# A decoder layer on one core: where the first token block's 128 expert dot products are taken

## The chip, the core and the metric

The kernel runs on one core of one Trainium2 chip. The metric is the device time of one execution in microseconds (us), from the first to the last instruction of the core and what lies around it. Six names of engines appear: PE (TensorE matmul; PEld is its weight load), DVE (VectorE), ACT (ScalarE), POOL (GpSimd, which also issues the gathers by index) and SP (SyncE, which issues most plain DMAs).

## What is computed

One decoder layer on 1024 tokens of width 1024. All branches read `x`; three of them (dilated attention, a gated recurrence, attention into a memory) are mixed by gates, and a product-key expert layer follows:

```python
proj = x @ w_in                       # q/k/v of attention | recurrence | memory q | 3 x 1024 gate columns
branches = [attention(proj), recurrence(proj), memory_attention(proj, mem)]
mix = sum_g sigmoid(gate_g + b_gate_g) * (branch_g @ w_branch[g])
h = LN(alpha * x + mix @ w_out)
q = h @ w_peer_q                      # 8 heads x 2 halves of 128
# per token and head: top 16 of 128 x 128 keys by two top-16 searches -> 128 experts idx, softmax gate
act = gelu(einsum('td,ted->te', h, u_tab[idx]))
out = LN(alpha * h + einsum('te,ted->td', gate * act, v_tab[idx]))
```

What matters here is the line of `act`: each token has 128 chosen rows of `peer_u`, and each row is dotted with the token's `h`. All of it is float32.

## The kernel before

The tokens are worked in two halves of 512. Each half goes through the same stages, and `cross` (a drain and a semaphore that PE, ACT and DVE all wait on) closes each of them:

- the head loop: four heads, 14 weight tiles each, attention and recurrence;
- the gated branch stage (`gated` on PE, L1188 to L1211): for each of eight column blocks j of 128 columns, three gate tiles (1024 x 128 weights of `w_in`, 24 matmuls) and three branch tiles (512 x 128 of `w_branch`, 12 matmuls). Gate tile b goes to PSUM bank `ps[0]`, branch tile b to `ps[1]`, in the order G0 B0 G1 B1 G2 B2. ACT puts a sigmoid over the gate bank, DVE multiplies the branch bank by it (`macc`, L2111), adds (L2114), and after B2 splits the sum into `m_hi` and `m_lo` (L2120, L2122);
- the out stage: `m @ w_out`, transposes, residual (L2135), then the layer norm and transposes of its result;
- the query stage: 16 tiles of `w_peer_q`, results sent to HBM (`qst`, L1611).

After both halves comes the expert phase, in which tables of keys are built and all of `peer_v` passes through PE while DVE takes the dots of blocks 1 to 7.

A weight tile passes through one of two buffers, `w_raw[0]` and `w_raw[1]`, in turn. SP loads it (`weight`, L647 to L651) once the tile two before has been split; ACT rounds it into `w_hi` (`weight_hi`, L1383) once PE has begun the tile before it and so is through with the one that used that buffer (`w_used`); POOL subtracts it into `w_lo` (`split_lo_only`, L845 to L849); PE does its matmuls with `w_hi`, then waits for `w_lo` and does the rest.

The dots of token block 0 are taken in the second half, beside these stages. POOL's `u_rows` (L859) gathers 128 rows of `peer_u` (one per token, 512 KB) into one slot of a ring of four, `e_ring`. Four such gathers share one small copy of indices into `icole` (L867), and a gather waits until the dot of the row that was in its slot before is done (`e_dots`). DVE's `e_rows` (L1876) multiplies the slot by `h1_up` in PSUM, adds up along the row (L1881), and copies four sums at a time to `coefe` (L1885). Eight rows go with each column block of the gated stage (64 in all), eight with each of four turns of the out stage (32), and eight with each of four turns of the query stage (32). POOL does in program order what it has: the `w_lo` of a tile, then the gathers that go with it. The gelu over the dots (`e_gelus`, ACT) comes behind the last tile of the query stage.

Of the kernel before, what the change touches and what calls it, by code (L numbers as in the profile page):

```python
# [27 lines left out]
F32 = mybir.dt.float32  # L28
# [6 lines left out]
P = 128  # L35
# [37 lines left out]
E_ROWS = 4  # L73
E_GROUPS = SLOTS // E_ROWS
E_MID, E_OUT, E_PQ = 8, 8, 8
G_OUT = E_MID * (D // P) // E_ROWS
G_PQ = G_OUT + E_OUT * (D // P // 2) // E_ROWS

# [11 lines left out]
NT_MID = 6  # L90
T_MID = NH * NT_HEAD
# [108 lines left out]
def layer(nc, A):  # L200
# [26 lines left out]
    with ctx:  # L227
# [157 lines left out]
        coef = coefe  # L385
        split_v = [[nc.alloc_sbuf_tensor_at(f"split_v{part}_{i}", [P, D], F32R, offset=where["u_ring"] + (2 * i + part) * D * 4)
# [62 lines left out]
        MP = Steps(sem("mid_pe"), "G0 B0 G1 B1 G2 B2".split())  # L449
# [27 lines left out]
        e_in = [sem(f"e_in{s}") for s in range(E_ROWS)]  # L477
# [37 lines left out]


# [73 lines left out]
        def _(sp):  # L590
# [119 lines left out]
            def mid_weight(skip, j, t):  # L710

                b, m = t // 2, T_MID // 2 + NT_MID // 2 * j + t // 2
                if t % 2 == 0:
                    weight(t % 2, skip + m, w_in[:, :, bass.ds(C_GATE + b * D + P * j, P)])
                else:
                    weight(t % 2, skip + m, w_br[:, b, :, bass.ds(P * j, P)], NH)
# [30 lines left out]
            def second_half():  # L747
# [4 lines left out]
                load_topk()  # L752
                with sp.Fori(0, NH) as h:
# [6 lines left out]
                for t in range(2):  # L760
                    mid_weight(LATER, 0, t)
# [3 lines left out]
                for t in range(2, NT_MID):  # L765
                    mid_weight(LATER, 0, t)
# [72 lines left out]
        def _(pool):  # L839
# [20 lines left out]
            def u_rows(first, last, group, slot):  # L860

                for k in range(first, last):
                    s, r, g = k % E_ROWS, k // E_ROWS % 2, group + k // E_ROWS
# [6 lines left out]
                    pool.indirect_dma_start(out=e_ring[:, s, :], out_offset=None, in_=u_tab,  # L870
                                            in_offset=bass.IndirectOffsetOnAxis(ap=icole[:, r, s:s + 1], axis=0)).then_inc(e_in[s], 16)
# [4 lines left out]
            for hf in range(NHALF):  # L876
                t0 = LATER * hf
                with pool.Fori(0, KD) as j:
                    for t in range(NT_MID):
                        split_lo_only(t % 2, t0 + T_MID // 2 + NT_MID // 2 * j + t // 2, KD if t % 2 == 0 else NH)  # L880
                        if hf == 1:
                            u_rows(E_MID * t // NT_MID, E_MID * (t + 1) // NT_MID, E_MID // E_ROWS * j, E_MID * j)
                with pool.Fori(0, KD // 2) as e:
                    for t in range(2):
                        split_lo_only(t, t0 + T_OUT // 2 + e)
                        if hf == 1:
                            u_rows(E_OUT * t // 2, E_OUT * (t + 1) // 2, G_OUT + E_OUT // E_ROWS * e, E_ROWS * G_OUT + E_OUT * e)
                with pool.Fori(0, PH // 2) as e:
                    for t in range(4):
                        split_lo_only(t % 2, t0 + T_PQ // 2 + 2 * e + t // 2)  # L890
                        if hf == 1:
                            u_rows(E_PQ * t // 4, E_PQ * (t + 1) // 4, G_PQ + E_PQ // E_ROWS * e, E_ROWS * G_PQ + E_PQ * e)

# [11 lines left out]
        def _(pe):  # L905
# [101 lines left out]
            for hf in range(NHALF):  # L1007
# [5 lines left out]
                with pe.Fori(0, NH) as h:  # L1013
# [169 lines left out]
                    values(2, 1)  # L1183
                cross(pe, boundary(hf, 1))


                def gated(j, t):

                    it = KD * hf + j
                    b, name = t // 2, f"{'GB'[t % 2]}{t // 2}"  # L1190
                    n = (t % 2, t0 + T_MID // 2 + NT_MID // 2 * j + t // 2)

                    if t % 2 == 0:
                        pe.wait_ge(MA.sem, MA.after(f"s{(b - 1) % 3}", it - (b == 0)))
# [1120 lines left out]
```

## Time and profile before

| what | us |
|---|---|
| median of three runs | 4224.91 |
| lowest and highest run | 4221.99, 4230.96 |
| the profiled execution's own time | 4228.72 |
| its span | 4226.6 |
| mean granted TensorE clock (share of full speed) | 0.945 |

The profile's times are from the start of the span. A line of a timeline is start, duration, engine, line of the kernel, operation, output<-input, and in brackets how long the engine had been idle and what ended that. A line of the groups gives the count, then busy us and mean ns of one, then idle us before them and what ended it. Work of the first half can be set against the same work of the second half, which has the dots beside it.

### The profile page before, as it was taken

The numbers are of one execution on the slowest core, as the hardware profiler recorded it, in microseconds if no ns is written. First come the engines' busy times: TensorE is split into PE (matmuls) and PEld (weight loads), VectorE is DVE, ScalarE is ACT, GpSimd is POOL, SyncE is SP. The second block draws the span as 40 slices with busy tenths as digits, with TensorE's granted clock in tenths as the row PEclk, the third lists the DMA queues.
The fourth block names the chain that finished last, engine by engine and source line by source line (L and its number), as shares of the span: only waits on it lengthen the run. The fifth ranks groups of instructions, "written<-read, shape, count | busy, mean of one in ns | idle before, by whom it ended". The sixth has DMA issues, their size and how long they took to land.

```text
span 4226.6 us, 46191 instructions
## 1 busy us (share of the span) xinstructions
PE 3707.9 (88%) x14431; PEld 2459.3 (58%) x14431; DVE 2705.7 (64%) x5477; ACT 1368.2 (32%) x2741; POOL 1550.9 (37%) x1317
## 2 busy tenths in 40 slices
PE   7999989899888799687437989799799999999998
PEld 5777867678777677475113445354354545545763
DVE  1444443307776765649899988988886878842550
ACT  1444443223434433126024042141240513314540
POOL 2555534230000176465455344443454444420000
PEclk8999999899999999796869999899899999999999
DMA  7667623355444377688999999999999999973557
GB/s 242 199 203 228 206 70 90 96 184 161 142 137 141 91 239 240 233 299 303 374 337 408 384 375 376 350 404 368 352 400 403 404 403 405 396 302 127 182 197 275
DMA packets 505249, 1133.37 MB, mean 268 GB/s; under 512 B 37932, under 2 KB 250076, under 8 KB 504832
## 3 DMA queue, kind: packets, MB, share of 16 engines
q1 hardware_dynamic: 336512, 570.42, 39.2%
q0 software_dynamic: 147456, 536.94, 33.3%
q10 hardware_dynamic: 21120, 24.12, 1.6%
q8 instruction: 70, 1.15, 0.1%
q14 instruction: 91, 0.75, 0.1%
HBM read 1044.28 MB, written 89.41 MB: 268 GB/s over the span
## 4 chain that ended last, share of the span: by engine, by line
PE 34%; DVE 13%; DMA 5%; issue 3%; ACT 1%; POOL 0%; DVEq 0%; ACTq 0%
PE ps L1277 26%; DVE u_ring L2212 6%; PE ps L1263 4%; DMA u_ring<-in_peer_u,pidx 4%; PE ps L1310 3%; DMA v_ring<-in_peer_v 1%; DVE hot L2204 1%; DVE hot L2205 1%; DVE split_v L2259 1%; ACT split_v L1688 0%; DVE pick_own L1843 0%; DVE pick_own L1848 0%; DVE got_own L1851 0%; PE h_up L1252 0%; DVE inds_own L1794 0%
## 5 line engine op out<-in xcount | busy, mean ns | idle before, releaser
L1277 PE MATMUL ps<-v_ring,table 128*128 128x512 f32 x3584 | 1595.0, 596 | 22.4 <-DMA v_ring<-in_peer_v 21.2
L899 POOL DMA_INDIRECT u_ring<-in_peer_u,pidx x896 | 861.5, 961 | 1005.1 <-DVE coefe L2212 921.2
L2212 DVE CUSTOM_DVE_ANT_0 u_ring<-u_ring,h_up 128x1024 f32<-128x1024 f32 x896 | 1061.3, 1217 | 157.2 <-DMA u_ring<-in_peer_u,pidx 145.7
L1277 PEld LDWEIGHTS ps<-v_ring,table 128*128 128x128 f32 x3584 | 664.4, 191 | 779.3 <-issue 727.3
L848 POOL TENSOR_TENSOR w_lo<-w_raw,w_hi 128x1024 fp32r<-128x1024 f32 x200 | 442.1, 2216 | 881.3 <-ACT w_hi L1383 875.7
L958 PE MATMUL ps<-x_hi,w_hi 128*128 128x512 f32 x1280 | 525.4, 410 | 68.7 <-ACT w_hi L1383 59.6
L961 PE MATMUL ps<-x_lo,w_hi 128*128 128x512 f32 x1280 | 511.8, 400 | 0.0
L1263 PEld LDWEIGHTS ps<-hot,hot 128*128 128x128 f32 x2048 | 281.1, 203 | 186.3 <-issue 104.9
L1656 ACT ACTIVATE table<-ps 128x512 f32<-128x512 f32 (+3 forms) x256 | 228.9, 894 | 426.4 <-PE ps L1263 370.4
L1644 ACT ACTIVATE hot<-hot,by_slot 128x128 f32<-128x128 f32 x1024 | 321.3, 387 | 111.3 <-DVE hot L2204 99.6
L1263 PE MATMUL ps<-hot,hot 128*128 128x128 f32 x2048 | 293.3, 289 | 61.4 <-DVE hot L2205 38.3
L958 PEld LDWEIGHTS ps<-x_hi,w_hi 128*128 128x128 f32 x1280 | 249.4, 195 | 136.8 <-ACT w_hi L1383 43.6
L967 PE MATMUL ps<-x_hi,w_lo 128*128 128x512 f32 x1280 | 316.3, 389 | 0.0
L2204 DVE TENSOR_TENSOR hot<-keys,by_slot 128x512 f32<-128x512 f32 x256 | 177.0, 692 | 178.5 <-PE ps L1263 155.9
L961 PEld LDWEIGHTS ps<-x_lo,w_hi 128*128 128x128 f32 x1280 | 249.1, 195 | 53.0 <-issue 1.9
L967 PEld LDWEIGHTS ps<-x_hi,w_lo 128*128 128x128 f32 x1280 | 240.3, 188 | 50.0
L1881 DVE CUSTOM_DVE_ANT_0 e_ring<-e_ring,h_up 128x1024 f32<-128x1024 f32 x128 | 155.3, 1221 | 167.1 <-DMA e_ring<-in_peer_u,icole 149.7
L856 POOL TENSOR_TENSOR w_hi<-w_raw,zero 128x1024 fp32r<-128x1024 f32 x56 | 111.5, 1991 | 260.9 <-PE ps L958 122.3
L1310 PE MATMUL ps<-split_v,split_c 128*128 128x512 f32 x768 | 186.3, 398 | 2.5 <-DVE split_v L2259 1.0
L1383 ACT ACTIVATE w_hi<-w_raw 128x1024 fp32r<-128x1024 f32 (+1 forms) x144 | 131.9, 916 | 145.6 <-DMA w_raw<-in_w_branch 41.5
L2205 DVE TENSOR_TENSOR hot<-keys,by_slot 128x512 f32<-128x512 f32 x256 | 175.6, 686 | 0.0
L1310 PEld LDWEIGHTS ps<-split_v,split_c 128*128 128x128 f32 x768 | 139.6, 188 | 49.0 <-DVE split_v L2259 19.5
(294 smaller groups left out, 4077.5 us busy)
## 6 DMA issues: line engine op xcount, KB each, us to landing
v_ring<-in_peer_v SPq DMA_DIRECT2D x576, 512.0 KB
w_raw<-in_w_in SPq DMA_DIRECT2D x104, 512.0 KB
wh_d<-w_hi SPq DMA_DIRECT2D x56, 512.0 KB, 2.7
wl_d<-w_lo SPq DMA_DIRECT2D x56, 512.0 KB, 4.2
w_hi<-wh_d SPq DMA_DIRECT2D x56, 512.0 KB, 3.7
w_lo<-wl_d SPq DMA_DIRECT2D x56, 512.0 KB, 3.7
w_raw<-in_w_peer_q SPq DMA_DIRECT2D x32, 512.0 KB
u_ring<-in_peer_u,pidx POOLq DMA_INDIRECT x896
```

What stands on the lines that cost most here:

```text
L848: pool.tensor_tensor(out=w_lo[b][:, 0:k, :], in0=w_raw[b][:, 0:k, :], in1=w_hi[b][:, 0:k, :].bitcast(F32), op=ALU.subtract).then_inc(w_spl ...
L899: pool.indirect_dma_start(out=u_ring[:, slot_of(n, k), :], out_offset=None, in_=u_tab, in_offset=bass.IndirectOffsetOnAxis(ap=pidx[n % 2][ ...
L958: first = pe.matmul(out, w_hi[b][:, k, :], hi[:, k, :], start=(k == 0), stop=False)
L961: pe.matmul(out, w_hi[b][:, k, :], lo[:, k, :], start=False, stop=False)
L967: last = pe.matmul(out, w_lo[b][:, k, :], hi[:, k, :], start=False, stop=(k == k_n - 1))
L1263: last = pe.matmul(build_bank(item)[:, P * m:P * m + P], hot2[sub % 2][:, m, :], hot1[sub % 2][:, m, :], start=True, stop=True)
L1277: last = pe.matmul(ps[2 * (n % 2) + c][:, :], table[:, row_of(n, i1), :], v_ring[:, j % V_TILES, HALF * c:HALF * c + HALF], start=(n == p ...
L1310: last = pe.matmul(ps[2 * (n % 2) + c][:, :], c_of[:, n % 2, a, :], v[:, HALF * c:HALF * c + HALF], start=(n == p and i == 0 and a == 0 an ...
L1644: last = act.activation(hot1[sub % 2][:, m, :], hot1[sub % 2][:, m, :], ACT.Copy, scale=by_slot[:, 2, t0 + m:t0 + m + 1])
L1656: last = act.activation(table[:, r0:r0 + near, t0:t0 + TOK].rearrange("p i t -> p t i"), src[:, :, 0:near], ACT.Copy)
L2204: dve.tensor_tensor(out=hot1[sub % 2][:, :, :], in0=numbers(NTILE * (n % 2)), in1=of(0), op=ALU.is_equal).then_inc(hot_one, 1)
L2212: dve.tensor_tensor_reduce(out=u_ring[:, slot_of(n, k), :], in0=u_ring[:, slot_of(n, k), :], in1=h1_up[:, :, :].rearrange("p c n -> p (c n)"),
```

## The change

All 128 rows of block 0 go with the gated stage: sixteen per column block, none with the out and query stages. The ring has eight slots (four new ones, `e_more`, in SBUF that is free at that time), and a group of four gathers waits once, for the dots of the group before last. In the gated stage, of both halves, the tiles of a column block come in the order G0 G1 G2 B0 B1 B2, each with a PSUM bank of its own; G0 and G1 of the first block stand on PE ahead of `cross`, and ACT's first three `w_hi` copies ahead of its `cross`. The gelu moves to the start of the query stage.

```diff
 E_ROWS = 4
+E_SLOTS = 2 * E_ROWS
-E_MID, E_OUT, E_PQ = 8, 8, 8
+MID_K = [D // P] * 3 + [4] * 3
+        e_more = [nc.alloc_sbuf_tensor_at(f"e_more{i}", [P, D], F32, offset=o)
+                  for i, o in enumerate((where["causal"], where["state"], where["state"] + 4 * D, where["bmv"] + 64))]
-        MP = Steps(sem("mid_pe"), "G0 B0 G1 B1 G2 B2".split())
+        MP = Steps(sem("mid_pe"), "G0 G1 G2 B0 B1 B2".split())
...
             def mid_weight(skip, j, t):
-                b, m = t // 2, T_MID // 2 + NT_MID // 2 * j + t // 2
-                if t % 2 == 0:
+                b, m = t % 3, T_MID // 2 + NT_MID // 2 * j + t // 2
+                if t < 3:
...
-            def u_rows(first, last, group, slot):
+            def u_rows(first, last, turn):
+                slot = E_SLOTS * turn
                 for k in range(first, last):
-                    pool.wait_ge(e_dots, E_ROWS * g + s + 1)
                     if s == 0:
+                        pool.wait_ge(e_dots, E_ROWS * g + E_ROWS)
                         pool.wait_ge(e_blk, 48)
+                        pool.wait_ge(o_split, 12)
                         pool.tensor_copy(icole[:, r, :], pidxe[:, bass.ds(slot + k, E_ROWS)]).then_inc(e_idx, 1)
...
-                        split_lo_only(t % 2, t0 + T_MID // 2 + NT_MID // 2 * j + t // 2, KD if t % 2 == 0 else NH)
-                        if hf == 1:
-                            u_rows(E_MID * t // NT_MID, E_MID * (t + 1) // NT_MID, E_MID // E_ROWS * j, E_MID * j)
+                        split_lo_only(t % 2, t0 + T_MID // 2 + NT_MID // 2 * j + t // 2, MID_K[t])
+                        if hf == 1 and t >= 2:
+                            u_rows(E_ROWS * (t - 2), E_ROWS * (t - 1), 2 * j)
...
+                pe.wait_ge(V.sem, V.after("vt2", NH * hf + NH - 1))
+                gated(0, 0)
+                pe.wait_ge(AC.sem, AC.after("q2", NH * hf + NH - 1))
+                gated(0, 1)
                 cross(pe, boundary(hf, 1))
...
+                for t in range(3):
+                    mid_hi(0, t)
+                cross(act, boundary(hf, 1))
+                mid_gates(0)
+                with act.Fori(1, KD) as j:
+                    for t in range(3):
+                        mid_hi(j, t)
+                    mid_gates(j)
...
                     for b in range(3):
                         if hf == 1:
-                            e_rows(2 * b, 2 * b + 2, E_MID // E_ROWS * j, E_MID * j)
+                            e_rows(E_ROWS * b, E_ROWS * b + E_ROWS, 2 * j)
...
                     if hf == 1:
-                        e_rows(6, 8, E_MID // E_ROWS * j, E_MID * j)
+                        e_rows(3 * E_ROWS, 4 * E_ROWS, 2 * j)
...
-                            if hf == 1:
-                                e_rows(4 * t, 4 * t + 4, G_OUT + E_OUT // E_ROWS * e, E_ROWS * G_OUT + E_OUT * e)
...
-                    with dve.Fori(0, PH // 2) as e:
-                        e_rows(0, E_PQ, G_PQ + E_PQ // E_ROWS * e, E_ROWS * G_PQ + E_PQ * e)
                     e_gates()
```

The first place is POOL in the second half's loop over column blocks (`w_lo_64` and `w_lo_65` are the two buffers' low parts, 128x1024 for a gate tile and 128x512 for a branch tile). Before, from the loop's start:

```order
L848 TENSOR_TENSOR w_lo_64<-w_raw_60,w_hi_62 128x1024
L864 ISA
L867 ISA
L867 COPY icole<-pidxe 128x4
L868 REGISTER_ALU
L870 DMA e_ring<-in_peer_u,icole 128x1024
L848 TENSOR_TENSOR w_lo_65<-w_raw_61,w_hi_63 128x512
L864 REGISTER_ALU
L870 DMA e_ring<-in_peer_u,icole 128x1024
```

And now, from the loop's start:

```order
L854 TENSOR_TENSOR w_lo_64<-w_raw_60,w_hi_62 128x1024
L854 TENSOR_TENSOR w_lo_65<-w_raw_61,w_hi_63 128x1024
L853 ISA
L854 TENSOR_TENSOR w_lo_64<-w_raw_60,w_hi_62 128x1024
L872 ISA
L875 ISA
L875 COPY icole<-pidxe 128x4
L876 REGISTER_ALU
L878 DMA e_ring<-in_peer_u,icole 128x1024 x4
L854 TENSOR_TENSOR w_lo_65<-w_raw_61,w_hi_63 128x512
```

The three gate tiles' low parts stand together, and each of the three branch tiles' stands behind a whole group of four gathers; a fourth group closes the block.

The second place is ACT between the head loop and the gated stage. Before, from the loop of the gated stage on:

```order
L1581 UNCONDITIONAL_BRANCH
L1581 ISA
L1380 REGISTER_ALU
L1383 ACT_TABLE_LOAD
L1383 ACTIVATE w_hi_62<-w_raw_60 128x1024
L1383 ACTIVATE w_hi_63<-w_raw_61 128x512
```

And now, from the end of the head loop on:

```order
L1413 REGISTER_ALU
L1413 COMPARE_AND_BRANCH
L1391 ACTIVATE w_hi_62<-w_raw_60 128x1024
L1391 ACTIVATE w_hi_63<-w_raw_61 128x1024
L1391 ACTIVATE w_hi_62<-w_raw_60 128x1024
L1596 ACT_TABLE_LOAD
L1596 ACTIVATE sgate<-ps,cols 128x512
```

The first copies no longer have a table load ahead of them, and in the loop from the second column block on (not shown) there is none at all, where before each turn had two.

## Rows read from the trace of the kernel before

**Rows 1.** Busy time by stage; columns: stretch, length, PE, PEld, DVE, ACT, POOL, clock, DMA share, GB/s.
```profile
554.00:771.60 217.60, 202.58 (x864) 162.31 (x864) 77.66 (x63) 76.59 (x88) 95.82 (x48) 0.98 0.31 88
771.60:826.70 55.10, 50.48 (x224) 40.43 (x224) 8.04 (x13) 14.24 (x17) 18.99 (x8) 0.97 0.44 133
...
845.90:937.40 91.50, 89.13 (x384) 73.36 (x384) 0.00 (x0) 26.54 (x32) 38.15 (x16) 0.97 0.51 168
1462.40:1695.60 233.20, 208.57 (x868) 166.14 (x868) 145.01 (x206) 76.55 (x88) 162.24 (x128) 0.96 0.70 229
1695.60:1774.30 78.70, 54.93 (x224) 42.46 (x224) 48.51 (x85) 14.48 (x17) 50.61 (x48) 0.87 0.90 307
...
1793.60:1895.90 102.30, 93.45 (x384) 75.63 (x384) 45.72 (x73) 27.92 (x34) 69.82 (x56) 0.93 0.86 297
```

**Rows 2.** Timeline of DVE about the gated stage, second half.
```profile
1472.83 3.56 DVE L2095 TENSOR_TENSOR o_lo<-branch,o_hi 128x2048 fp32r<-128x2048 f32 x1
...
1692.83 1.21 DVE L1881 CUSTOM_DVE_ANT_0 e_ring<-e_ring,h_up 128x1024 f32<-128x1024 f32 x1
...
1694.88 0.69 DVE L2122 TENSOR_TENSOR m_lo<-macc,m_hi 128x512 f32 x1
```

**Rows 3.** Timeline of POOL, one group of four gathers, out stage, second half.
```profile
1710.58 0.18 POOL L867 COPY icole<-pidxe 128x4 uint32 x1 [3.04 <-DVE dotse L1881]
1711.58 0.98 POOL L870 DMA_INDIRECT e_ring<-in_peer_u,icole  x1 [0.81 <-POOL icole L867]
...
1715.35 0.94 POOL L870 DMA_INDIRECT e_ring<-in_peer_u,icole  x1 [0.30 <-issue]
1716.31 2.39 POOL L848 TENSOR_TENSOR w_lo<-w_raw,w_hi 128x1024 fp32r<-128x1024 f32 x1
```

**Rows 4.** Groups by line and form, gated stage, second half (1476 to 1696 us).
```profile
L1881 DVE CUSTOM_DVE_ANT_0 e_ring<-e_ring,h_up 128x1024 f32<-128x1024 f32 x64 | 77.5, 1220 | 84.0 <-DMA e_ring<-in_peer_u,icole 81.1 <-DVE macc L2114 2.1 <-DVE o_lo L2095 0.5
L870 POOL DMA_INDIRECT e_ring<-in_peer_u,icole x63 | 64.8, 1028 | 22.0 <-POOL icole L867 12.2 <-issue 8.9
L848 POOL TENSOR_TENSOR w_lo<-w_raw,w_hi 128x1024 fp32r<-128x1024 f32 x23 | 55.4, 2408 | 37.2 <-ACT w_hi L1383 37.1
L848 POOL TENSOR_TENSOR w_lo<-w_raw,w_hi 128x512 fp32r<-128x512 f32 x23 | 29.9, 1299 | 0.4
L867 POOL COPY icole<-pidxe 128x4 uint32 x15 | 5.0, 331 | 0.0
```

**Rows 5.** Timeline of SP's queue, gated stage, second half: two weight loads issued.
```profile
1479.74 0.37 SPq L651 DMA_DIRECT2D w_raw<-in_w_in  x1
...
1513.90 0.37 SPq L651 DMA_DIRECT2D w_raw<-in_w_in  x1
```

**Rows 6.** Timeline of ACT: the splits that waited for those loads, then one of the query stage.
```profile
1483.83 1.06 ACT L1383 ACTIVATE w_hi<-w_raw 128x1024 fp32r<-128x1024 f32 x1 [0.36 <-DMA w_raw<-in_w_in]
...
1520.35 1.28 ACT L1383 ACT_TABLE_LOAD   x1 [2.31 <-DMA w_raw<-in_w_in]
...
1845.76 1.06 ACT L1383 ACTIVATE w_hi<-w_raw 128x1024 fp32r<-128x1024 f32 x1 [2.88 <-DMA w_raw<-in_w_peer_q]
```

**Rows 7.** Timeline of POOL: the split that freed the query stage's buffer; a slower gather.
```profile
1835.84 2.40 POOL L848 TENSOR_TENSOR w_lo<-w_raw,w_hi 128x1024 fp32r<-128x1024 f32 x1
...
1490.26 1.23 POOL L870 DMA_INDIRECT e_ring<-in_peer_u,icole  x1 [0.16 <-issue]
```

**Rows 8.** Timeline of DVE: the dot of the last row in rows 3.
```profile
1721.03 1.22 DVE L1881 CUSTOM_DVE_ANT_0 e_ring<-e_ring,h_up 128x1024 f32<-128x1024 f32 x1
```

**Rows 9.** Timelines of ACT and PE at the start of the gated stage, first half.
```profile
551.94 0.63 ACT L1418 ACTIVATE msum<-msum 128x512 f32<-128x512 f32 x1
554.42 1.28 ACT L1383 ACT_TABLE_LOAD   x1 [1.85 <-DVEq L574]
...
556.92 0.77 PE L958 MATMUL ps<-x_hi,w_hi 128*128 128x512 f32 x1 [12.31 <-ACT w_hi L1383]
```

**Rows 10.** Waits, first half, 554 to 772 us: total us, times, longest.
```profile
PE ps L958 <- ACT w_hi L1383: 21.5, 16, 12.3
```

More of the change, by code:

```diff
@@ L476, in layer @@
         e_blk = sem("e_blk")
-        e_in = [sem(f"e_in{s}") for s in range(E_ROWS)]
+        e_in = [sem(f"e_in{s}") for s in range(E_SLOTS)]
         e_idx, e_moved = sem("e_idx"), sem("e_moved")
@@ L513, in apart, with e_row @@
             eng.sem_inc(waited, 1)
+        def e_row(s):
+            return e_ring[:, s, :] if s < E_ROWS else e_more[s - E_ROWS][:, :]
         def dots_before(n, k):
@@ L752, in second_half @@
                 load_topk()
+                for t in range(2):
+                    mid_weight(LATER, 0, t)
                 with sp.Fori(0, NH) as h:
@@ L759, in second_half @@
                         ready(t % 2, NT_HEAD // 2 * h + t // 2, stored(NT_HEAD * h + t))
-                for t in range(2):
-                    mid_weight(LATER, 0, t)
+                mid_weight(LATER, 0, 2)
                 sp.wait_ge(tk_out, 32 * NB + 32)
@@ L764, in second_half @@
                 load_e_block()
-                for t in range(2, NT_MID):
+                for t in range(3, NT_MID):
                     mid_weight(LATER, 0, t)
@@ L1183, in _ @@
                     values(2, 1)
-                cross(pe, boundary(hf, 1))
                 def gated(j, t):
                     it = KD * hf + j
-                    b, name = t // 2, f"{'GB'[t % 2]}{t // 2}"
+                    b = t % 3
                     n = (t % 2, t0 + T_MID // 2 + NT_MID // 2 * j + t // 2)
-                    if t % 2 == 0:
-                        pe.wait_ge(MA.sem, MA.after(f"s{(b - 1) % 3}", it - (b == 0)))
-                        last = tile(n, x_hi, x_lo, KD, ps[0][:, :])
+                    if t < 3:
+                        pe.wait_ge(MA.sem, MA.after(f"s{b}", it - 1))
+                        last = tile(n, x_hi, x_lo, KD, ps[b][:, :])
                     else:
-                        pe.wait_ge(MV.sem, MV.after(f"g{(b - 1) % 3}", it - (b == 0)))
+                        pe.wait_ge(MV.sem, MV.after(f"g{b}", it - 1))
                         pe.wait_ge(o_split, 6 * hf + 2 * b + 2)
-                        last = tile(n, o_hi[:, NH * b:NH * b + NH, :], o_lo[:, NH * b:NH * b + NH, :], NH, ps[1][:, :])
-                    last.then_inc(*MP.mark(name))
-                for t in range(NT_MID):
+                        last = tile(n, o_hi[:, NH * b:NH * b + NH, :], o_lo[:, NH * b:NH * b + NH, :], NH, ps[3 + b][:, :])
+                    last.then_inc(*MP.mark(f"{'GB'[t // 3]}{b}"))
+                pe.wait_ge(V.sem, V.after("vt2", NH * hf + NH - 1))
+                gated(0, 0)
+                pe.wait_ge(AC.sem, AC.after("q2", NH * hf + NH - 1))
+                gated(0, 1)
+                cross(pe, boundary(hf, 1))
+                for t in range(2, NT_MID):
                     gated(0, t)
-                    if hf == 1 and t == 0:
+                    if hf == 1 and t == 2:
                         pe.wait_ge(e_blk, 48)
@@ L1871, in topk_gates, with e_rows @@
                                   in1=tk.gsm[:, 1, :].unsqueeze(2).to_broadcast([P, PH, TOPK]), op=ALU.mult).then_inc(*TK.mark("gate"))
-            def e_rows(first, last, group, slot):
+            def e_rows(first, last, turn):
+                slot = E_SLOTS * turn
                 for k in range(first, last):
-                    s, r, g = k % E_ROWS, k // E_ROWS % 2, group + k // E_ROWS
+                    s, r, g = k % E_ROWS, k // E_ROWS % 2, 2 * turn + k // E_ROWS
                     if s == 0:
```

40 lines of the change are left out of this document (17 added, 23 removed).

## The prediction

> **What bounds the kernel now.** I read the busy times by stage first, as the change touches two stages of both halves and empties two others of the dots. The first half does the same matrix work without dots, so each stage has its own control [rows 1]. I cut the stretches at the last instruction of each stage: the end of the last `m_lo` (771.6 and 1695.6 us), of the last residual addition (826.7 and 1774.3), of the last `x_lo` after the norm (845.9 and 1793.6), and of the query stage (937.4; 1895.9 with the gates behind the dots). The reader is to see three things there. With the dots beside it the gated stage takes 233.2 us against 217.6, the out stage 78.7 against 55.1, the query stage 102.3 against 91.5. In the gated stage PE is the busiest (202.6 of 217.6 us without dots), but POOL goes from 95.8 to 162.2 us, DVE from 77.7 to 145.0 and the DMA share from 0.31 to 0.70, with only 64 of the 128 rows. So the question is which of these has room for the other 64. Then I read POOL's timeline for the price of a group of four gathers [rows 3], the groups by form for the other prices of that stage [rows 4], and the timelines of SP, ACT and POOL for how long a weight load takes once its buffer is free [rows 5 to 7].
>
> **POOL's new work per column block.** Three low parts of gate tiles at 2.41 us and three of branch tiles at 1.30 [rows 4] are 11.1 us; they only change order. A group of four gathers took 1716.31 - 1710.58 = 5.73 us from its index copy to the next low part: copy, 0.81 of waiting for it, and four gathers of 0.94 to 0.98 that stand 0.30 apart [rows 3]. With the means of the gated stage (copy 0.33, gathers 1.03) it would be 0.33 + 0.81 + 4 x 1.03 + 3 x 0.30 = 6.2 [rows 4]; that mean holds the slow gathers at the stage's start, so I take 5.8. Four groups are 23.2, and a block is 34.3 us of POOL. The rate of the stage today is 233.2 / 8 = 29.2 us per block [rows 1]. POOL becomes what sets the stage.
>
> **A wait that is added.** POOL now does G0, G1, G2 of a block one behind the other. G2 uses the buffer of G0: SP may load it when G0's low part is done, then ACT rounds it (1.06 us, [rows 6]), and only then can POOL go on. Meanwhile POOL has just G1's 2.41 us. Before, G1's own work, gathers and other tiles stood between. A load took 1483.83 - 1479.74 = 4.1 us in a calm moment and 1520.35 - 1513.90 = 6.4 in another [rows 5, 6]; I take the middle, 5.3. So POOL idles 5.3 + 1.1 - 2.4 = 4.0 us per block, and nothing covers that: the gathers are behind G2 in POOL's order. A block takes 38.3.
>
> The Trainium skill's page DMA: Bandwidth & Descriptors (section Anatomy of one DMA — SWDGE (gpsimd) path) fits a transfer at 2.0 us and its bytes over 436,000 per us, 3.2 us for these 512 KB. By that the idle time would be 1.9 us, and the end would come seven times 2.1 us earlier, at about 4250. The trace does not agree: no load above is under 4.1 us, so the sum keeps 5.3.
>
> **The gated stage of the second half.** The first gather now waits for the last `o_lo`, which ends at 1472.83 + 3.56 = 1476.4 [rows 2]; the first three low parts are done before. Block 0 then needs four groups and three branch parts, 4 x 5.8 + 3.9 = 27.1, to 1503.5, and seven more blocks 7 x 38.3 = 268.1, to 1771.6. The last gather began 1.0 before that. Its dot starts 1721.03 - 1715.35 = 5.7 us after it [rows 3, 8], and from the last dot to the end of `m_lo` it is 1694.88 + 0.69 - 1692.83 = 2.7 [rows 2]. The stage ends at 1779.0 instead of 1695.6: **+83.5 us**.
>
> **What else could set this stage.** DMA: the two gated stages move the same weights, so 64 gathers took 0.70 x 233.2 - 0.31 x 217.6 = 95.8 us of all engines, 1.5 each [rows 1]. 128 gathers and the weights are 192 + 67 = 259 us, in some 303: busy to 0.86, not the bound, though it is why loads are not short. DVE: 145.0 us [rows 1] and 64 more dots of 1.22 + 0.08 with their copies, some 90, are 235 of 303. PE: 209 of 303. A gather waits for the dots of the group before last, begun about 14 us earlier; a dot follows its gather by 5.7, so this wait costs nothing unless rows take twice as long. PE will stand still for some 4 us before each branch tile's low part. That costs nothing by itself, since POOL goes on regardless; it would if PE's beginning of a tile came later than ACT's turn to round the next one.
>
> **Stages that lose the dots.** Out stage 78.7 - 55.1 = **-23.6**; query stage 102.3 - 91.5 = **-10.8**, since the first half shows both without them [rows 1]. The gelu, moved ahead of the first query result, lies in ACT's wait for PE. The norm between is the same.
>
> **First half and start.** ACT ends the head loop at 551.94 + 0.63 = 552.6. Today its first copy waits for `cross` and a table load and starts at 554.42 + 1.28 = 555.7 [rows 9]; now it starts at 552.6, so PE's first tile comes 3.1 us earlier. In the second half this is worth nothing, as the gathers wait for `o_lo`. Behind the first tile PE waited 21.5 - 12.3 = 9.2 us for ACT in this stage [rows 10]. Long tiles first, own banks and no table loads in the loop take that away except at a block's first tile: its load is freed by the second of three short tiles, and I leave half a us for each of seven, 3.5. Gain 3.1 + 9.2 - 3.5 = **-8.8**. Bounds: 3.1, if the waits stay, and 12.3.
>
> **The sum.** 83.5 - 23.6 - 10.8 - 8.8 = +40.3 us. On the profiled execution's own 4228.7 us that is 4269.0; the median of the runs, 4224.9, lies 3.8 below it, so I forecast **4265 us**, 1.0% slower. About 0.2%, 8.4 us, is what a measurement of this kernel can tell from no change.
>
> **Rivals.**
> *The reload is hidden.* Were G2's load there when POOL comes to it, a block would take 34.3: seven times 4.0 us less, 4237. For it: a first load of 4.1 us already takes 1.2 off the idle. Against: even that leaves 2.8, and the buffer cannot be freed sooner. With parts of both it spans 4225 to 4250. Chance 0.18.
> *Faster: gathers without a wait for each row are issued back to back.* Today each gather waits for its slot's dot, and 0.30 us stand between two [rows 3]; the change drops three of four such waits. If the gap goes, a block is 34.3 - 12 x 0.30 = 30.7, and with a hidden reload DMA decides: 192 us of gathers and seven blocks' weights, 59, from 1476.4 on reach 1727.4, and with the last dot and `m_lo` 1730. That is +34.6 - 23.6 - 10.8 - 12.3 = -12.1, **4213 us**. It decides where a gather comes every 1.05 us or sooner. For it: one gather behind a low part began after 0.16 [rows 7]. Against: the 0.30 are put down to issue, not to a dot [rows 3]. Chance 0.08.
> *Longer loads, slower gathers.* In the query stage, with a DMA share of 0.86 [rows 1], a load took 1845.76 - (1835.84 + 2.40) = 7.5 us [rows 6, 7]. With that the idle time is 6.2, seven times 2.2 more: 4280; with groups of 6.2 instead of 5.8, 8 x 4 x 0.4 = 13 more: 4293. A gather also took 1.23 instead of 0.94 beside DVE's additions [rows 7]; with all of them so, a block would gain 16 x 0.25 = 4 us, and the end 32: 4297. Chance 0.14.
> The Trainium skill's page SBUF — State Buffer (section SBUF: two separate sides) says of a DVE operation in a two-port mode that it locks POOL out, so that it cannot write the descriptors of a gather; by that rule this last rival is the one to come, and the one slow gather among the rows agrees with it, though it doesn't show its cause.
>
> **How the numbers follow.** The forecast (4250 to 4280) has 0.60, the hidden reload 0.18, the longer loads 0.14, the faster rival 0.08. Slower by over 0.2% is the forecast, the longer loads and all of the hidden reload that lies above 4233, 0.11: 0.85. Within 0.2%: the rest of the hidden reload, 0.07. Faster: 0.08. The range goes from 4230, the hidden reload with the most that the first half can give and groups of 5.73, to 4292, nearly the end of longer loads and slower groups; the faster rival, the bottom of the hidden reload and the top of the longer loads stay out.
>
> **What would show it.** In the profile of the changed kernel, the second half's gated stage should take about 315 us with POOL busy in nearly all of it but for one wait of some 4 us per block ahead of G2's low part, put down to ACT; gathers 1.24 apart; DMA share near 0.85; PE waiting for `w_lo` before each branch tile; out and query stages at 55 and 91 us; the first half's gated stage near 209. A block of 31 us or less, or a group under 5 us, would make the prediction wrong on the fast side; POOL waiting for dots, or loads over 8 us, on the slow side.

## The result, and the profile of the changed kernel

The changed kernel took 4285.99 us, the median of four runs (4281.40 to 4288.13), beside 4223.45 us (4221.89 to 4230.96) for the kernel before: a ratio of **1.0144, 95% interval 1.013 to 1.0159**. It is slower by 62.5 us, where 4265 with a range of 4230 to 4292 was forecast. The profiled execution took 4284.44 us with a span of 4282.6, 56.0 more than the span before. What is called the branch stage below is the head loop up to its last instruction on VectorE, the last `branch`; the gated stage follows it. The stages first, as in [rows 1] (first half gated and out; second half gated, out and query), cut at the same instructions but for the first, which begins earlier:

```profile
541.00:759.70 218.70, 204.14 (x885) 168.21 (x884) 80.17 (x72) 64.49 (x81) 93.03 (x48) 0.96 0.30 87
759.70:815.80 56.10, 51.45 (x224) 41.08 (x224) 8.02 (x14) 14.26 (x17) 18.98 (x8) 0.94 0.43 131
1452.50:1780.20 327.70, 237.47 (x868) 181.74 (x867) 250.28 (x351) 54.77 (x72) 217.33 (x208) 0.87 0.78 265
1780.20:1836.40 56.20, 51.54 (x224) 41.14 (x224) 8.02 (x14) 14.26 (x17) 18.99 (x8) 0.94 0.43 131
1855.60:1947.20 91.60, 89.65 (x384) 73.68 (x384) 1.21 (x2) 28.15 (x34) 38.23 (x16) 0.97 0.45 146
```

The out and query stages of the second half now read like those of the first, 56.2 and 91.6 us. The gated stage of the second half takes 327.7 us instead of 233.2. No engine is busy all through it: VectorE for 250.3 us, PE for 237.5, POOL for 217.3, the DMA engines for 0.78 of it. (The first stretch begins at 541.0 and so holds 21 matmuls of the head loop too; counted from the end of the branch stage at 554.4 the gated stage takes 205.4 us instead of 217.5.) PE's same 868 matmuls of the second half take 237.5 us instead of 208.6, at a mean granted clock of 0.87 instead of 0.96, but PE too stands waiting. So the waits decide. These are the longest of the second half's stage (engine, line, what it waited for: us in total, times, longest):

```profile
ACT w_hi L1391 <- DMA w_raw<-in_w_in: 138.7, 21, 8.6
PE ps L971 <- POOL w_lo L854: 77.3, 29, 8.6
...
DVE e_ring L1899 <- DMA e_ring<-in_peer_u,icole: 51.7, 28, 6.1
...
POOL w_lo L854 <- ACT w_hi L1391: 27.7, 7, 4.4
```

Everybody waits for POOL or for what POOL must first set free: PE 77.3 us for low parts, ScalarE 138.7 us for loads whose buffer POOL frees, VectorE 51.7 us for rows. POOL itself waits 27.7 us, seven times some 4 us, for ScalarE's high part. POOL's timeline shows the start of the stage and the turn from one block to the next:

```profile
1452.10 5.00 POOL L854 TENSOR_TENSOR w_lo<-w_raw,w_hi 128x1024 fp32r<-128x1024 f32 x2 [531.96 <-ACT w_hi L1391]
1461.04 2.40 POOL L854 TENSOR_TENSOR w_lo<-w_raw,w_hi 128x1024 fp32r<-128x1024 f32 x1 [3.94 <-ACT w_hi L1391]
1475.83 0.18 POOL L875 COPY icole<-pidxe 128x4 uint32 x1 [12.39 <-DVE o_lo L2113]
1476.97 1.12 POOL L878 DMA_INDIRECT e_ring<-in_peer_u,icole  x1 [0.96 <-POOL icole L875]
...
1540.57 0.94 POOL L878 DMA_INDIRECT e_more<-in_peer_u,icole  x1 [0.30 <-issue]
1541.53 4.68 POOL L854 TENSOR_TENSOR w_lo<-w_raw,w_hi 128x1024 fp32r<-128x1024 f32 x2
1550.17 2.41 POOL L854 TENSOR_TENSOR w_lo<-w_raw,w_hi 128x1024 fp32r<-128x1024 f32 x1 [3.96 <-ACT w_hi L1391]
1552.52 0.19 POOL L875 COPY icole<-pidxe 128x4 uint32 x1
1553.52 1.29 POOL L878 DMA_INDIRECT e_ring<-in_peer_u,icole  x1 [0.81 <-POOL icole L875]
1555.12 0.94 POOL L878 DMA_INDIRECT e_ring<-in_peer_u,icole  x1 [0.31 <-issue]
1556.36 0.94 POOL L878 DMA_INDIRECT e_ring<-in_peer_u,icole  x1 [0.30 <-issue]
...
1558.57 1.30 POOL L854 TENSOR_TENSOR w_lo<-w_raw,w_hi 128x512 fp32r<-128x512 f32 x1
```

The reader is to see three things. A group of four gathers takes 1558.57 - 1552.52 = 6.05 us here and 5.74 behind the next low part; gathers stand 1.24 us apart, 0.94 of work and 0.30 of issue, as in [rows 3]. Between the last gather of a block (1540.57) and the first of the next stand the three low parts of the gate tiles and an idle time of 3.96 us ahead of G2's. And at the start of the stage POOL stands idle for 12.39 us: it has finished the three low parts, and the index copy at 1475.83 waits for VectorE's `o_lo`. VectorE's timeline tells why:

```profile
1451.82 0.69 DVE L1938 TENSOR_TENSOR branch<-og,msum 128x512 f32 x1 [0.24 <-DVE og L1938]
1465.08 1.23 DVE L2111 CAST o_hi<-branch 128x2048 fp32r<-128x2048 f32 x1 [12.57 <-PEq L579]
...
1473.27 2.29 DVE L2113 TENSOR_TENSOR o_lo<-branch,o_hi 128x2048 fp32r<-128x2048 f32 x1
```

The branch stage ends with the last `branch` at 1452.51. VectorE then stands for 12.57 us at the stage boundary, until PE has crossed it (L579 is the wait of `cross`), and PE crosses only behind G0 and G1. In the kernel before, `o_hi` began 0.14 us behind the branch stage:

```profile
1461.62 0.69 DVE L1920 TENSOR_TENSOR branch<-og,msum 128x512 f32 x1 [0.24 <-DVE og L1920]
1462.45 1.23 DVE L2093 CAST o_hi<-branch 128x2048 fp32r<-128x2048 f32 x1
```

The load that POOL's idle time waits for, on SP's queue and on ScalarE, where it is used:

```profile
1544.15 0.37 SPq L656 DMA_DIRECT2D w_raw<-in_w_in  x1
```
```profile
1549.03 1.06 ACT L1391 ACTIVATE w_hi<-w_raw 128x1024 fp32r<-128x1024 f32 x1 [6.54 <-DMA w_raw<-in_w_in]
```

G0's low part frees the buffer about 1543.9, SP issues the load at 1544.15, and ScalarE begins on it 4.88 us later. The seven such loads that POOL waits for take 4.3 to 5.3 us.

### The profile page after: what moved, and what is told of

Same layout as the page of the kernel before. It is cut to its first block, busy times and chain, and to the rows that moved or that the text cites. A ratio compares the mean times of both kernels' runs of the same rounds, so it can differ in the third digit from the quotient of the medians.

```text
span 4282.6 us, 46036 instructions
## 1 busy us (share of the span) xinstructions
PE 3730.8 (87%) x14431; PEld 2477.0 (58%) x14431; DVE 2720.3 (64%) x5477; ACT 1327.6 (31%) x2711; POOL 1542.8 (36%) x1317
## 3 DMA queue, kind: packets, MB, share of 16 engines
q1 hardware_dynamic: 336512, 570.42, 38.9%
## 4 chain that ended last, share of the span: by engine, by line
PE 35%; DVE 16%; issue 6%; DMA 5%; POOL 3%; ACT 1%; PEld 0%; POOLq 0%; DVEq 0%; PEldq 0%; ACTq 0%; SPq 0%
PE ps L1285 26%; DVE u_ring L2226 6%; PE ps L1271 4%; DMA u_ring<-in_peer_u,pidx 4%; PE ps L1318 2%; PE ps L962 1%; PE ps L965 1%; PE ps L971 1%; POOL w_lo L854 1%; DMA v_ring<-in_peer_v 1%; DVE split_v L2273 1%; ACT split_v L1705 1%; POOL e_ring L878 1%; POOL e_more L878 1%; DVE hot L2218 1%
## 5 line engine op out<-in xcount | busy, mean ns | idle before, releaser
L854 POOL TENSOR_TENSOR w_lo<-w_raw,w_hi 128x1024 fp32r<-128x1024 f32 (+1 forms) x200 | 441.0, 2209 | 930.1 <-ACT w_hi L1391 925.1
L962 PE MATMUL ps<-x_hi,w_hi 128*128 128x512 f32 x1280 | 523.8, 409 | 34.4 <-ACT w_hi L1391 25.0
L1271 PE MATMUL ps<-hot,hot 128*128 128x128 f32 x2048 | 295.7, 291 | 55.5 <-DVE hot L2219 29.8
L962 PEld LDWEIGHTS ps<-x_hi,w_hi 128*128 128x128 f32 x1280 | 251.4, 196 | 91.8 <-DVE og L1938 18.4
L965 PEld LDWEIGHTS ps<-x_lo,w_hi 128*128 128x128 f32 x1280 | 250.3, 196 | 54.4 <-issue 1.9
L971 PEld LDWEIGHTS ps<-x_hi,w_lo 128*128 128x128 f32 x1280 | 240.7, 188 | 68.0 <-POOL w_lo L854 18.1
```

The lines of the kernel that those rows point to most:

```text
L854: pool.tensor_tensor(out=w_lo[b][:, 0:k, :], in0=w_raw[b][:, 0:k, :], in1=w_hi[b][:, 0:k, :].bitcast(F32), op=ALU.subtract).then_inc(w_spl ...
L962: first = pe.matmul(out, w_hi[b][:, k, :], hi[:, k, :], start=(k == 0), stop=False)
L965: pe.matmul(out, w_hi[b][:, k, :], lo[:, k, :], start=False, stop=False)
L971: last = pe.matmul(out, w_lo[b][:, k, :], hi[:, k, :], start=False, stop=(k == k_n - 1))
L1271: last = pe.matmul(build_bank(item)[:, P * m:P * m + P], hot2[sub % 2][:, m, :], hot1[sub % 2][:, m, :], start=True, stop=True)
```

## The experiments

All are ratios to the kernel before, run in turn with it on one chip; where a verdict needs less than the interval can tell, it is taken from the stage in the profile. Two stretches that no version alters show what scatters there: from the first half's gated stage to the end of the second branch stage 690.8 to 696.2 us, and the expert stage behind the query stage 2328.3 to 2336.2, over eleven profiled executions. Rows of the table were measured on different chips in part, so small differences between two of them are read from the stages. The blocks are the seven distances between the ends of `m_lo`, and the gated stage (second half) goes from the end of the branch stage to the last of them:

| kernel | time, us | ratio (interval) | branch stage's end to first gather, us | blocks, us | gated stage, us |
|---|---|---|---|---|---|
| before | 4223.5 | 1 | 8.0 | 24.3 to 31.2 | 233.3 |
| changed | 4286.0 | 1.0144 (1.013 to 1.0159) | 24.5 | 36.2 to 38.4 | 327.7 |
| e1, early crossing | 4280.1 | 1.0116 (1.0099 to 1.0133) | 18.2 | 35.8 to 38.3 | 321.1 |
| e2, rows spread | 4288.0 | 1.0132 (1.0112 to 1.0152) | 24.4 | 37.8 to 40.1, the first 31.5 | 330.9 |
| e3, both | 4285.2 | 1.0126 (1.0109 to 1.0144) | 18.1 | 35.7 to 39.5, the first 31.3 | 318.0 |
| e5, short dots | 4286.1, one run | | 24.5 | 37.1 to 38.9 | 323.2 |
| e6, quarter rows | 4276.1, one run | | 24.4 | 37.0 to 38.1 | 317.7 |
| e7, e3 with quarter rows | 4251.9, one run | | 18.1 | 31.6 to 34.4, the first 42.5 | 293.3 |
| e4, order alone | 4226.8 | 0.9996 (0.9986 to 1.0006) | 18.4 | 26.7 to 28.5 | 238.6 |
| e9, order, early crossing | 4223.9 | 0.9986 (0.9975 to 0.9997) | 14.4 | 23.7 to 29.8 | 232.5 |
| e8, twelve rows a block | 4229.7 | 1.0003 (0.9992 to 1.0015) | 18.1 | 28.8 to 31.7 | 263.3 |

**e1: PE crosses first, in the second half.** ScalarE's high parts of G1 and G2 stand behind its own crossing too, since G1's buffer comes free only with PE's first matmul.

```
+                if hf == 1:
+                    cross(pe, boundary(hf, 1))
...
                 gated(0, 0)
...
                 gated(0, 1)
-                cross(pe, boundary(hf, 1))
+                if hf == 0:
+                    cross(pe, boundary(hf, 1))
```

> The changed kernel, with one piece undone in the second half alone: PE crosses the stage boundary ahead of G0 and G1 of block 0 (and ScalarE ahead of the high parts of G1 and G2), as the kernel before did. Theory A (in the changed kernel VectorE's o_hi of the second half waits 12.57 us for PE's crossing, which now stands behind G0 and G1, and the first gather waits for o_lo until 1475.8): o_hi starts within 1 us of the end of the branch stage, o_lo ends some 11 us after it instead of 23.1, the first gather goes out about 12 us earlier, and since the blocks behind it are a chain on POOL the whole time falls by 10 to 12 us, to about 4275. Theory B (the blocks are bound by the transfers or by PE, and the start is hidden): within 3 us of the changed kernel, at 4286, since PE now does G0 and G1 12 us later.

VectorE begins `o_hi` 0.14 us behind the branch stage, as theory A said:

```profile
1454.29 0.69 DVE L1944 TENSOR_TENSOR branch<-og,msum 128x512 f32 x1 [0.24 <-DVE og L1944]
1455.12 3.17 DVE L2117 CAST o_hi<-branch 128x2048 fp32r<-128x2048 f32 x1
1458.32 4.37 DVE L2119 TENSOR_TENSOR o_lo<-branch,o_hi 128x2048 fp32r<-128x2048 f32 x1
1462.62 1.22 DVE L2117 CAST o_hi<-branch 128x2048 fp32r<-128x2048 f32 x1
1463.87 4.44 DVE L2119 TENSOR_TENSOR o_lo<-branch,o_hi 128x2048 fp32r<-128x2048 f32 x1
1468.23 1.21 DVE L2117 CAST o_hi<-branch 128x2048 fp32r<-128x2048 f32 x1
1469.48 2.29 DVE L2119 TENSOR_TENSOR o_lo<-branch,o_hi 128x2048 fp32r<-128x2048 f32 x1
```

But the six instructions then take 1471.77 - 1455.12 = 16.65 us instead of 10.48: the first `o_hi` takes 3.17 us beside POOL's low parts and 1.22 without, `o_lo` 4.37 and 4.44 beside them and 2.29 without. POOL's timeline shows the low parts at just that time, and idle by the third `o_lo`:

```profile
1454.56 5.98 POOL L854 TENSOR_TENSOR w_lo<-w_raw,w_hi 128x1024 fp32r<-128x1024 f32 x2 [535.37 <-ACT w_hi L1394]
1463.76 2.39 POOL L854 TENSOR_TENSOR w_lo<-w_raw,w_hi 128x1024 fp32r<-128x1024 f32 x1 [3.22 <-ACT w_hi L1394]
1472.03 0.18 POOL L875 COPY icole<-pidxe 128x4 uint32 x1 [5.88 <-DVE o_lo L2119]
```

So the early crossing gives 12.4 us and loses 6.2 of it over these three instructions. The first gather goes out 18.2 instead of 24.5 us behind the branch stage, and the gated stage is 6.6 us shorter. That the low parts slow the three is read from their times; no run takes them away. Theory A's place is right, its size is half. (The ratios of e1 and of the changed kernel lie 0.0028 apart, some 12 us, but their intervals overlap.) The Trainium skill's page SBUF — State Buffer (section SBUF: two separate sides) says that a VectorE operation with two inputs in SBUF and a POOL operation that reads SBUF shut each other out for a whole instruction; the 2.1 us that each `o_lo` grows by, beside low parts of 2.4, agree with it.

**e2: the rows spread over POOL's order, blocks 1 to 7.** `rows[t]` to `rows[t + 1]` are the gathers behind low part t.

```
-                        if hf == 1 and t >= 2:
-                            u_rows(E_ROWS * (t - 2), E_ROWS * (t - 1), 2 * j)
+                        if hf == 1:
+                            u_rows(rows[t], rows[t + 1], 2 * j)
...
+                mid_low(0, (0, 0, 0, 4, 8, 12, 16))
+                with pool.Fori(1, KD) as j:
+                    mid_low(j, (0, 0, 4, 6, 10, 13, 16))
```

> The changed kernel with another order on POOL alone, in blocks 1 to 7 of the second half: four gathers stand between the low parts of G1 and G2, two between G2 and B0, four, three and three behind B0, B1 and B2 (the changed kernel: none, none until G2, then four behind each of G2, B0, B1, B2). No instruction is added but the number of gathers per place. Theory A (a block is POOL's own 34.3 us of work plus the 4.0 us that it idles ahead of G2's low part for the reload): the idle time is filled in seven blocks, the block goes from 38.6 to 34.5 us, the stage loses 25 to 29 us, and the time is about 4259. Theory B (the 16 DMA engines set the pace, share 0.78 of the stage): the block stays at 38.6, the time at 4286. Theory C (VectorE sets it with 31.3 us of busy time a block and the waits between): half the gain at most, about 4272.

Theory A fell, and the numbers are theory B's. The idle time ahead of G2's low part is gone, and 2.3 to 6.8 us a block stand ahead of G1's. The first distance is 31.5 us and the others 37.8 to 40.1, 38.0 on average as against 37.8. Nothing was gained by taking away the one wait that POOL had.

**e3: both edits.**

> The first two edits together. Theory A, both gains stand in one chain on POOL and add up: 4286 - 11 - 27 = 4248, still slower than the kernel before (4223) by 25. Theory B, one of them hides the other (as where PE's h1 rows come late once the gathers start early): no more than the larger one, 4259.

Neither: the gated stage is 9.7 us shorter (318.0 us), the start's 6.6 and 3.1 more, where the spread order was to give 27; and this profile is of the fastest of five executions, 4273.7 us beside a median of 4285.2. Its interval overlaps that of the changed kernel; the sum of 38 us is excluded. One turn of a block shows what POOL waits for there, on POOL, SP and ScalarE:

```profile
1603.19 1.29 POOL L854 TENSOR_TENSOR w_lo<-w_raw,w_hi 128x512 fp32r<-128x512 f32 x1
1604.63 0.95 POOL L878 DMA_INDIRECT e_more<-in_peer_u,icole  x1 [0.16 <-issue]
1605.89 0.94 POOL L878 DMA_INDIRECT e_more<-in_peer_u,icole  x1 [0.30 <-issue]
1607.13 0.94 POOL L878 DMA_INDIRECT e_more<-in_peer_u,icole  x1 [0.31 <-issue]
1608.09 2.39 POOL L854 TENSOR_TENSOR w_lo<-w_raw,w_hi 128x1024 fp32r<-128x1024 f32 x1
1616.75 2.37 POOL L854 TENSOR_TENSOR w_lo<-w_raw,w_hi 128x1024 fp32r<-128x1024 f32 x1 [6.26 <-ACT w_hi L1398]
```
```profile
1604.70 0.37 SPq L656 DMA_DIRECT2D w_raw<-in_w_in  x1
```
```profile
1615.61 1.06 ACT L1398 ACTIVATE w_hi<-w_raw 128x1024 fp32r<-128x1024 f32 x1 [8.52 <-DMA w_raw<-in_w_in]
```

B2's low part frees G1's buffer, and SP issues the load at 1604.70, together with three gathers. ScalarE can begin on it at 1615.61: **10.9 us**, the longest of six such loads of G1 (6.8 to 10.9), against 4.3 to 5.3 for G2's in the changed kernel, where no gather follows a load of G2. What fills POOL's gap makes the load late.

**e5: hardly any dots.** `in0`, `in1` and `out` of the dot cut to `[:, 0:64]`.

> The changed kernel with VectorE's work for block 0 nearly left out: each of the 128 dot products reads 64 of its 1,024 columns (the output of block 0 is thereby another one); the gathers, their order and their bytes stay. Theory A (a block is POOL's 34.3 us and the 4 us ahead of G2's low part; VectorE with 31 us a block is beside it): the block stays at 38.2 us, gathers stay 1.24 us apart, the time stays within 4 us of 4286. Theory B (the dots slow POOL's descriptor work or the gathers' landing): gathers stand closer than 1.24 us, a block falls below 36 us, the time below 4265.

Theory A: 4286.13 us, blocks of 37.1 to 38.9, gathers as far apart as before. VectorE, the busiest engine of the stage, doesn't set its length.

**e6: quarter rows.**

```
+    u_quarter = A["peer_u"].rearrange("l e (q d) -> (l e q) d", q=4)
...
-   pool.indirect_dma_start(out=e_row(k % E_SLOTS), out_offset=None, in_=u_tab,
+   pool.indirect_dma_start(out=e_row(k % E_SLOTS)[:, D - D // 4:D], out_offset=None, in_=u_quarter,
```

> The changed kernel with the same number of gathers in the same order, each of 256 columns of a row instead of 1,024 (128 KB instead of 512 KB; the dots run over these 256 columns four times, so the output of block 0 is another one). Theory A (the idle time ahead of G2's low part is the time from issue to landing of one weight load, 5.3 us, whatever else the DMA engines carry, as the kernel with the new order alone also shows 3.1 to 4.4 us there): the block stays at 38.2 us within 0.7, the time within 6 us of 4286. Theory B (the load waits behind the gathers' backlog): the idle time falls by 2 us or more, the block below 36.5, the time below 4270.

Nearer theory A, but past its bounds: blocks of 37.0 to 38.1, 37.3 on average where it gave 38.2 within 0.7, the idle time at 3.09 to 3.34 us instead of 3.33 to 4.36. The time, 4276.1, lies outside the 6 us that I had given it: 10 us less in this one run, and 10.0 in its gated stage, 6.5 of them before the first `m_lo` (56.6 us behind the branch stage instead of 63.1). The load takes 1589.28 - 1585.22 = 4.06 us here:

```profile
1585.22 0.37 SPq L657 DMA_DIRECT2D w_raw<-in_w_in  x1
```
```profile
1589.28 1.06 ACT L1392 ACTIVATE w_hi<-w_raw 128x1024 fp32r<-128x1024 f32 x1 [7.41 <-DMA w_raw<-in_w_in]
```

So of the 4.0 us that POOL idles in the changed kernel, 0.8 belong to the gathers' bytes and 3.2 to a load that takes 4.06 us even beside a quarter of the bytes. A gather costs POOL the same with 128 KB as with 512: here 0.96 and 1.00 us on average, there 0.97 and 0.99.

**e7: e3 with quarter rows.**

> PE's and ScalarE's crossing ahead of the tiles in the second half and the spread order of POOL together, and gathers of 256 columns instead of 1,024 as in the run before. With full rows the spread order moved POOL's idle time from G2's low part to G1's (5.3 to 6.8 us a block) and blocks stayed at 36 to 40 us. Theory A (there the reload of G1 waits for the backlog of the gathers issued just ahead of it; the DMA engines bound the spread order): with a quarter of the bytes POOL's idle time goes, the block falls to 34.3 to 35 us and the gated stage ends some 25 us earlier than with full rows. Theory B (the reload's own time from issue to landing, with ScalarE's high part, is longer than what stands between, whatever the gathers carry): idle ahead of G1 stays over 4 us and the block at 38.

Theory A. The idle time between blocks is gone, and four of the seven distances are 34.3 or 34.4 us, which is what POOL's work was put at; the mean of all is 34.7 (the first is 42.5, the last two 31.6 and 31.7). These are ends of `m_lo` on VectorE; on POOL itself, from a block's first gather to the next block's, it is 32.1, 34.1 and five times 34.4 us, where the changed kernel has 37.4 to 38.7. G1's load is issued and used at

```profile
1565.77 0.37 SPq L657 DMA_DIRECT2D w_raw<-in_w_in  x1
```
```profile
1569.72 1.06 ACT L1399 ACTIVATE w_hi<-w_raw 128x1024 fp32r<-128x1024 f32 x1 [4.55 <-DMA w_raw<-in_w_in]
```

3.95 us here and up to 4.3 in the others, against 6.8 to 10.9 with full rows in the same order. And the steady stretch of blocks in e3 and e7, columns as in [rows 1]:

```profile
1542.80:1733.30 190.50, 148.93 (x544) 112.08 (x543) 137.12 (x215) 33.99 (x45) 136.87 (x131) 0.88 0.84 283
```
```profile
1549.30:1686.80 137.50, 112.86 (x434) 86.18 (x433) 123.88 (x174) 27.19 (x36) 111.13 (x104) 0.90 0.44 130
```

With full rows the 16 DMA engines are busy to 0.84 and move 283 GB/s, the changed kernel's 282 (1515.6 to 1744.0 us, share 0.83). So two different waits end at about the same 38 us: in the changed kernel POOL's order with one bare reload, in the spread order the reload behind the rows. The Trainium skill's page DMA: Bandwidth & Descriptors (section Queues, rings and completion order) says that a DMA engine takes turns between the queues, a packet at a time. The packets that the profile counts are 0.5 KB for the loads (23,520 for 11.80 MB in the changed kernel's stage from 1542.8 to 1733.3 us) and 3.6 KB for the gathers (11,533 for 41.99); they needn't be the packets of that rule. With them a load in turns with full rows would be late by their bytes; 10.9 against 3.95 us agrees, though no run here shows the turns themselves.

**e4: the order alone,** the dots where the kernel before has them, two gathers behind each of the last four low parts of a block.

> The kernel before with only the new order of the tiles: three gate tiles first, each sum in a bank of its own, G0 and G1 ahead of the boundary, and the 128 dot products where they were (64 beside the gated branch stage, two gathers behind each of the last four low parts of a block, 32 beside the output stage, 32 beside the query stage, ring of four). Theory A (the order gains in the first half and the moved gathers are the whole loss): the first half gives 10 to 12 us as in the changed kernel, the second half's gated stage starts its gathers 9 us later after the branch stage and stays near 233 us, the out and query stages stay at 78.7 and 102.4: 4223 - 11 = 4212, faster than both. Theory B (the new order itself costs in the second half, through the reload ahead of G2's low part with gathers beside it, 4.0 us a block): 4212 + 8 x 4 = 4244.

Neither theory. The first half gives its 12 us (205.0 for 217.5), and the second half's gated stage takes 5.3 more: its first block ends 46.8 us behind the branch stage instead of 39.3, the others take 27.4 on average, as before (27.7). The profiled span is 2.3 us shorter, the ratio shows no difference. I had the later start in the forecast and took it for hidden, the very step that the prediction failed at.

**e9: e4 with the crossing of e1.**

> The kernel before with the new order of tiles alone (dot products where they were) and PE's crossing ahead of the tiles in the second half. With the order alone the ratio was 0.9996: the first half's gain of 6 to 10 us was given back by the later start of the dots in the second half. Theory A (it was given back by the crossing): 6 us less, as the same edit gave in the changed kernel, ratio 0.998. Theory B (it was given back elsewhere): 0.9996 again.

Theory A by the stage: 232.5 us for the gated stage instead of 238.6, and `o_hi` 0.14 us behind the branch stage instead of 12.57 (this profile is of the fastest of twelve executions). The ratio, 0.9986, can't tell it from e4's 0.9996, as their intervals overlap. It is the lowest ratio of all versions, and its interval stays under 1, but the gain of 0.14% is less than the 0.2% that I had called the least to be told from no change.

**e8: twelve rows a block, 32 beside the query stage.** Block by block POOL's gathers stand as 0, 3, 2, 3, 1, 3 behind its six low parts:

```
+SPREAD = (0, 0, 3, 5, 8, 9, 12)
...
+                    with pool.Fori(1, KD // 2) as jj:
+                        for par in range(2):
+                            mid_low(2 * jj + par, SPREAD, 12 * par, 3 * jj)
```

> The changed kernel with 12 instead of 16 dot products beside each column block of the gated branch stage (spread over the block's low parts: none, three, two, three, one, three), the other 32 beside the query stage as in the kernel before, none beside the output stage, and PE's crossing ahead of the tiles in the second half. Theory A (POOL's time per gather sets the block): POOL has 11.1 + 12 x 1.24 + 3 x 1.0 = 29 us a block, near the 27.4 of the kernel with 8 rows a block and the new order; the stage is 13 us longer than there, the output stage 22.5 shorter: some 10 us under the kernel with the new order and the early crossing (ratio 0.9986), ratio 0.996. Theory B (the transfers set it: 12 full rows and a block's weights are 8.65 MB, at the 280 GB/s of the stage with 16 rows 31 us, and the reloads wait behind the backlog of the gathers as in the spread order with 16): 29 us or more longer in the stage, 1.000 or above.

Theory B's numbers: blocks of 30.2 to 31.7 us for the most part, 263.3 for the stage, 30.8 more than in e9, and the 22.7 that the output stage gives back don't pay for it.

```profile
1505.40:1661.00 155.60, 135.95 (x545) 106.03 (x545) 106.46 (x171) 33.59 (x45) 118.58 (x107) 0.95 0.86 280
```

The DMA engines are busy to 0.86 and move 280 GB/s, as with 16 rows. That they set this block too is argued from that share; no run of its own shows it.

## Why the prediction was right, and which step failed

The measured time is in the range, but above the 4250 to 4280 of the forecast itself. It lies where *Longer loads, slower gathers* (4280 to 4297) was put, though neither of that rival's prices came: what was missing is another step.

**The stage of the second half** was to be 83.5 us longer and is 94.4 longer. From the end of `o_lo` on the working held: 302.6 us were put from there to the end of the stage, 304.6 were measured. On POOL, block 0 was put at 27.1 and took 1502.97 - 1475.83 = 27.1, from the first index copy to G0 of the next block; a later block was put at 38.3 and took 38.4 on average of seven. A group was put at 5.8 and took 5.7 to 6.05; the idle time at 4.0, measured 27.7 in seven; the load at 5.3, measured 4.9 on average. The 3.2 us that the prediction sets beside this come from the fit of the Trainium skill's page DMA: Bandwidth & Descriptors (section Anatomy of one DMA — SWDGE (gpsimd) path) for DMAs that POOL issues; the loads here are SP's, and the shortest of a gate tile followed here took 3.87 us. e5 excludes VectorE in the one run that it has, and e7 shows 34.4 for the block without the idle time.

**The step that failed** is "The first gather now waits for the last `o_lo`, which ends at 1472.83 + 3.56 = 1476.4", with its other half, "In the second half this is worth nothing, as the gathers wait for `o_lo`". That is where `o_lo` ends in the kernel before, 14.1 us behind the branch stage. The change puts PE's crossing behind G0 and G1, and VectorE waits for it: `o_lo` ends 23.1 us behind the branch stage. So the second half doesn't only get nothing from its own early tiles, it loses 9.0 us, which eat most of what the first half gained. I had read that ScalarE no longer waits for the crossing, and not who else does. e1 shows the place and 6.3 us of it. The other 2.7 are VectorE's six instructions, which take 16.65 us there beside POOL's low parts and took 13.9 in the kernel before (1462.45 to 1476.39, with the `o_lo` of 3.56 us in [rows 2]).

**Stages that lose the dots**: -23.6 forecast, -22.5 measured; -10.8 and -10.7. **First half**: -8.8 forecast, -12.1 measured. PE's first tile comes 556.92 - 554.01 = 2.9 us earlier (3.1 said), and the 9.2 us of later waits are gone [rows 9, 10]; the 3.5 us that I left for the first tiles of seven blocks never came. PE waits once for ScalarE in this stage, ahead of its first tile:

```profile
PE ps L962 <- ACT w_hi L1391: 9.1, 1, 9.1
```

**The sum** of these, 94.4 - 22.5 - 10.7 - 12.1 = 49.1, leaves 6.9 of the span's 56.0: 2.0 between the halves and 4.7 in the expert stage, both inside the scatter of the eleven executions, and 0.2 elsewhere. The forecast of +40.3 was short by 10.9 for the stage, 1.2 for the others, and 3.3 too careful in the first half, which hid a part of the step that failed. The medians lie 62.5 apart and the spans 56.0; that difference, too, is scatter between executions.

**The rivals.** *The reload is hidden* did not come, and not only for the reason given: e2 and e3 hide it, and the load of G1 is late instead. "DMA ... not the bound" holds for the changed order and ends where POOL's gap is filled. *Gathers back to back*: they stay 1.24 us apart, with dots (changed) and nearly without (e5). *Longer loads, slower gathers*: the loads that POOL waits for are at most as long as my middle value, 5.3 us, and gathers take 0.97 and 0.99 us on average. So the rule of the Trainium skill's page SBUF — State Buffer (section SBUF: two separate sides), by which VectorE shuts POOL out, hardly shows as a price on the gathers here. In the kernel before, the first two gathers took 2.59 and 2.83 us beside `o_hi` and `o_lo`; in the changed kernel no gather goes out before `o_lo` has ended.

## What to carry to other kernels

When work is moved ahead of a stage boundary, list every engine that waits at that boundary and what its first instruction behind it releases: an engine with early work holds back all the others. When an engine's only idle time is a wait for a load, filling it with more transfers can make that very load late; try it with the same instructions and fewer bytes before counting the gain. An emptied stage gives back its own price, not the one of the stage that takes the work: 12 rows a block cost more than the output stage gave back.

## What the runs showed that I had not expected

A copy of four numbers a partition on VectorE (`coefe` from `dotse`) takes 1.67 us on average in the changed kernel, 0.36 with quarter rows and 0.21 with short dots. What differs is what stands beside it. In the changed kernel 26 of the 32 copies overlap a low part on POOL and take 2.01 us on average, and the other six take 0.17. This one ends at 1546.24, and the two low parts shown above, from 1541.53 on, end at 1546.21:

```profile
1541.98 4.26 DVE L1903 COPY coefe<-dotse 128x4 f32 x1
```

With short dots no copy meets a low part, but 11 of the 16 additions into `macc` do; these take 3.32 us on average instead of 0.69. That the low parts hold them is read from these times; no run takes the low parts away. The dots, with one input in PSUM, take 1.22 us beside a low part and without. None of this sets the length: with short dots the copies take 46.6 us less and the additions 27.3 more, and the blocks are as long as before. The copies in the changed kernel, with quarter rows and with short dots, then the additions with short dots:

```profile
L1903 DVE COPY coefe<-dotse 128x4 f32 x32 | 53.3, 1665 | 4.6
```
```profile
L1905 DVE COPY coefe<-dotse 128x4 f32 x32 | 11.5, 359 | 4.6
```
```profile
L1903 DVE COPY coefe<-dotse 128x4 f32 x32 | 6.7, 209 | 4.8 <-DVE dotse L1899 0.4
```
```profile
L2132 DVE TENSOR_TENSOR macc<-macc 128x512 f32<-128x512 f32 x16 | 40.0, 2497 | 0.5
```
